# Ten panels with x's two parts in one 512-column product, and memory weights turned a panel later

## What was changed

In the stages `qc`, `gc`, `ga` and `gb2` (ten panels), each `w_hi` tile is multiplied by x's high and low parts in one product of 512 columns, for which the two parts lie in one tile `x_both`; the `w_lo` tile is multiplied by the high part into the first 256 columns of the same bank. Each of a panel's two column tiles has a bank of its own, by the panel's parity. ScalarE copies the second half of the bank to SBUF, VectorE adds the first half to it, and scales the sum by the rows' factors. Besides, `x_weights` and `x_out` of the memory attention stand one panel later in the schedule of stage `qka`, the second pair two panels later.

```diff
--- before.py
+++ after.py
@@ -327,7 +327,7 @@
 
     between([], "vb")
     between([[], [], [], [("x_logits", 0)]], "qc", "gc")
-    between([[("x_weights", 0)], [("x_out", 0), ("x_logits", 1)], [("x_weights", 1)], [("x_out", 1)]], "qka")
+    between([[], [("x_weights", 0)], [("x_out", 0), ("x_logits", 1)], [], [("x_weights", 1)], [("x_out", 1)]], "qka")
     between([[("rope",), ("spatial",)], [], [("rope_turn", 0)], [("rope_turn", 1)]], "va2", "vt")
     between([[("a_logits", 0)], [], [("a_weights", 0)]], "ga")
     between([[("a_out", 0), ("a_logits", 1)], [], [("a_weights", 1)]], "gb2")
@@ -349,6 +349,7 @@
                FIRST["kv"] + 1: ("mem", 0, 1), FIRST["qs"]: ("mem", 2, 3), FIRST["vb"]: ("blk2", 2, 3)}
 INSIDE = {(k, j) for k, *js in TURN_INSIDE.values() for j in js}
 ROWS_AFTER = {FIRST["fb"]: "mix0", FIRST["up0"]: "ffn0", FIRST["up1"]: "ffn1", FIRST["qs"]: "mem", FIRST["vb"] + 1: "blk2"}
+BOTH_PARTS = ("qc", "gc", "ga", "gb2")
 SCHEDULE = schedule()
 POOL_SPLITS = (FIRST["wo0"] + 1,)
 LEVEL_AT = {FIRST["qa"] + i: li for i, li in enumerate(ORDER)}
@@ -385,7 +386,8 @@
             a = shift_of(n, LO_SHIFT)
             return lo_room[n % RING][:, a:a + 2048]
 
-        XH, XL = (fixed(n, [P, KT, T], F32R) for n in ("x_hi", "x_lo"))
+        x_both = fixed("x_both", [P, 2, KT, T], F32R)
+        XH, XL = x_both[:, 0, :, :], x_both[:, 1, :, :]
         h = fixed("h", [P, TT, D])
         xn_at = top[0]
         xn = fixed("xn", [P, TT, D])
@@ -573,6 +575,10 @@
         def pb(n):
 
             return 6 + PANELS[n][1] if PANELS[n][0] == "mk" else 4 + n % 4
+
+        def part_bank(n, c):
+
+            return 6 - 2 * (n % 2) + c
 
         def wide_bank(stage, block, t):
 
@@ -948,6 +954,22 @@
                             turn_inside()
                             if n == FIRST["wo2"]:
                                 y_turn(1, 1)
+                elif stage in BOTH_PARTS:
+                    wv = [w.rearrange("p (k n) -> p k n", k=KT) for w in (wh, wl)]
+                    for c in range(2):
+                        b = part_bank(n, c)
+                        claim(b, ("summed_parts", n, c))
+                        for k in range(KT):
+                            if c == 0:
+                                input_ready(k)
+                                if k == 2 and n - 1 in ROWS_AFTER:
+                                    norm_row(ROWS_AFTER[n - 1])
+                            pe.matmul(bank[b][:, :].rearrange("p (s b h) -> p s b h", s=2, h=2), wv[0][:, k, c * P:(c + 1) * P],
+                                      x_both[:, :, k, :].rearrange("p s (h b) -> p s b h", h=2), start=(k == 0), stop=False, skip_group_check=True)
+                            mm = pe.matmul(bank[b][:, 0:T].rearrange("p (b h) -> p b h", h=2), wv[1][:, k, c * P:(c + 1) * P],
+                                           xh[:, k, :].rearrange("p (h b) -> p b h", h=2), start=False, stop=(k == KT - 1), skip_group_check=True)
+                        if c == 0:
+                            mm.then_inc(*mark("product", ("column0", n)))
                 elif kind == "F":
                     b = pb(n)
                     claim(b, ("ev", n))
@@ -1394,8 +1416,18 @@
                         act.wait_ge(*at(("pe", n) if t else ("tok0", n)))
                         for dst, q in parts_of:
                             act.activation(dst, row_in_order(wide_bank(stage, block, t))[:, q, :], func, scale=rstd[norm][:, t:t + 1]).then_inc(*mark("projected", ("a", n, t), ev))
-                elif kind == "F" and stage in ("qb", "gc", "ga", "gb2"):
-
+                elif kind == "F" and stage in ("qb", *BOTH_PARTS):
+
+                    if stage in BOTH_PARTS:
+                        dst = {"qc": qc, "gc": gc, "ga": ga, "gb2": ubs}[stage]
+                        if stage == "ga" and i == 0:
+                            act.wait_ge(*at(("tr", "rope", 5)))
+                        for c in range(2):
+                            act.wait_ge(*at(("pe", n) if c else ("column0", n)))
+                            rest_part = bank[part_bank(n, c)][:, T:2 * T].rearrange("p (b h) -> p h b", h=2)
+                            act.activation(halves(dst[:, 2 * i + c, :]), rest_part, ACT.Copy).then_inc(*mark("rest_part", ("rest_part", n, c)))
+                        if stage == "qc":
+                            return
                     dst = {"qb": qf, "gc": gc, "ga": ga, "gb2": ubs}[stage][:, c2, :]
                     act.wait_ge(*at(("scaled", n)))
                     act.activation(dst, dst, ACT.Silu).then_inc(*mark("projected", ev))
@@ -1819,6 +1851,16 @@
                         taps(n - 1)
                     if i >= 3:
                         ffn_lo(l, i - 3)
+                elif stage in BOTH_PARTS:
+                    dst = {"qc": qc, "gc": gc, "ga": ga, "gb2": ubs}[stage]
+                    for c in range(2):
+                        dve.wait_ge(*at(("rest_part", n, c)))
+                        v = halves(dst[:, 2 * i + c, :])
+                        dve.tensor_tensor(v, bank[part_bank(n, c)][:, 0:T].rearrange("p (b h) -> p h b", h=2), v, ALU.add).then_inc(*mark("parts_summed", ("summed_parts", n, c)))
+                    dve.wait_ge(*at(("rows", NORM_OF[stage])))
+                    dve.wait_ge(*at(("summed_parts", n, 1)))
+                    event = ev if stage == "qc" else ("scaled", n)
+                    dve.tensor_tensor(dst[:, c2, :], dst[:, c2, :], row2(NORM_OF[stage]), ALU.mult).then_inc(*mark("scaled", event))
                 elif kind == "F":
 
                     dve.wait_ge(*at(("pe", n)))
```

## The program it belongs to

```python
h = rms_norm(x, norm_g[layer])
(qa, ka, va, ga, ub, vb, gb, qc, gc, ma, mb, mc) = split_cols(h @ w_in[layer], IN_SPLITS)
...
out_a = moba_attention(qa, ka, va) * jax.nn.silu(ga)
out_b = gmlp_spatial_gate(ub, vb, gmlp_ln_g[layer], w_spatial[layer], b_spatial[layer]) * jax.nn.silu(gb)
mem_n = rms_norm(mem, mem_norm_g[layer])
out_c = memory_cross_attention(qc, mem_n, w_mem_kv[layer]) * jax.nn.silu(gc)
y = (jax.nn.sigmoid(ma) * (out_a @ w_branch_a[layer])
     + jax.nn.sigmoid(mb) * (out_b @ w_branch_b[layer])
     + jax.nn.sigmoid(mc) * (out_c @ w_branch_c[layer]))
x = x + y @ w_out[layer]
```

## Where the time went without the edit

| what | value |
|---|---|
| median of three runs | 940.18 us (940.09 to 940.27) |
| the profiled execution: time, span | 939.73 us, 938.0 us |
| TensorE busy in the span | 924.8 us (99%), 6182 matmuls |
| VectorE, ScalarE, GpSimd busy | 675.6 us, 576.1 us, 141.9 us |
| granted TensorE clock, mean | 0.998 |
| narrow products of line 968 with x | 3 x 720, 278, 275 and 275 ns each |

### Profiler output for the unedited kernel

One profiled execution on the slowest core, in us unless ns is written; L12 is line 12 of the kernel. 1 busy time (PEld: TensorE's weight loads), 2 busy tenths in 40 slices (PEclk: granted clock), 3 DMA queues, 4 the chain that ended last, 5 costly groups with the idle time before them and its releaser, 6 DMA issues.

```text
span 938.0 us, 15460 instructions
## 1 busy us (share of the span) xinstructions
PE 924.8 (99%) x6182; PEld 853.2 (91%) x6182; DVE 675.6 (72%) x958; ACT 576.1 (61%) x817; POOL 141.9 (15%) x131
## 2 busy tenths in 40 slices
PE   8999999999999999999999999999999999999997
PEld 8988899999988888888999998888988999988886
DVE  5796768989954677986899896467665576874655
ACT  6958866666633676885766664466565475454443
POOL 5203203343320000000233331001000000000011
PEclk9999999999999999999999999999999999999999
DMA  9754267767576555346777655646635553555541
GB/s 295 231 180 158 67 180 204 208 186 203 202 257 238 181 179 179 133 138 180 191 202 203 182 211 193 214 144 220 236 133 178 173 179 136 189 200 195 203 174 49
DMA packets 159655, 173.66 MB, mean 185 GB/s; under 512 B 4126, under 2 KB 120464, under 8 KB 159584
## 3 DMA queue, kind: packets, MB, share of 16 engines
q1 hardware_dynamic: 157248, 167.06, 55.6%
q0 software_dynamic: 2160, 5.41, 1.8%
q10 hardware_dynamic: 176, 0.20, 0.1%
HBM read 171.59 MB, written 1.07 MB: 184 GB/s over the span
## 4 chain that ended last, share of the span: by engine, by line
PE 83%; issue 5%; ACT 5%; DVE 4%; DMA 1%; POOL 1%; POOLq 0%; ACTq 0%; DVEq 0%
PE bank L968 31%; PE bank L939 29%; PE bank L1001 15%; ACT w_hi L1317 2%; PE bank L1032 1%; PE bank L989 1%; DMA w_raw<-in_ab_w_in 1%; PE bank L1106 1%; DVE w_lo L1676 1%; PE bank L1052 1%; ACT le L1435 1%; DVE x_lo L1690 0%; ACT L1435 0%; PE bank L1200 0%; PE bank L1199 0%
## 5 line engine op out<-in xcount | busy, mean ns | idle before, releaser
L1676 DVE TENSOR_TENSOR w_lo<-w_raw,w_hi 128x2048 fp32r<-128x2048 f32 x154 | 351.9, 2289 | 168.6 <-ACT w_hi L1317 168.2
L1317 ACT ACTIVATE w_hi<-w_raw 128x2048 fp32r<-128x2048 f32 x155 | 296.8, 1919 | 215.3 <-PE bank L968 93.0
L968 PE MATMUL bank<-x_hi,w_hi 128*128 128x256 f32 x720 | 200.1, 278 | 0.6 <-DVE w_lo L1682 0.3
L968 PE MATMUL bank<-x_lo,w_hi 128*128 128x256 f32 x720 | 198.0, 275 | 0.0
L968 PE MATMUL bank<-x_hi,w_lo 128*128 128x256 f32 x720 | 198.0, 275 | 0.0
L968 PEld LDWEIGHTS bank<-x_hi,w_hi 128*128 128x128 f32 x720 | 138.2, 192 | 2.1 <-DVE w_lo L1682 0.7
L968 PEld LDWEIGHTS bank<-x_lo,w_hi 128*128 128x128 f32 x720 | 138.2, 192 | 0.1
L968 PEld LDWEIGHTS bank<-x_hi,w_lo 128*128 128x128 f32 x720 | 138.2, 192 | 0.0
L939 PE MATMUL bank<-w_hi,x_hi 128*128 128x512 f32 x348 | 134.5, 386 | 1.6 <-DVE kaT L1840 1.0
L939 PE MATMUL bank<-w_lo,x_hi 128*128 128x512 f32 x348 | 131.9, 379 | 0.0
L939 PE MATMUL bank<-w_hi,x_lo 128*128 128x512 f32 x348 | 131.9, 379 | 0.0
(11 more groups left out here) (373 smaller groups left out, 1466.3 us busy)
## 6 DMA issues: line engine op xcount, KB each, us to landing
w_raw<-in_ffn_up SPq DMA_DIRECT2D x88, 512.0 KB, 5.1
w_raw<-in_w_in SPq DMA_DIRECT2D x35, 1024.0 KB, 5.0
w_raw<-in_ffn_down SPq DMA_DIRECT2D x22, 1024.0 KB, 4.9
w_raw<-in_ab_w_in SPq DMA_DIRECT2D x13, 1024.0 KB, 5.5
w_raw<-in_ple_gate SPq DMA_DIRECT2D x8, 1024.0 KB, 5.0
w_raw<-in_c_w_in SPq DMA_DIRECT2D x6, 1024.0 KB, 5.1
w_raw<-in_ab_w_out SPq DMA_DIRECT2D x4, 1024.0 KB, 4.9
w_raw<-in_w_mem_kv SPq DMA_DIRECT2D x4, 1024.0 KB, 5.5
```

The lines of the kernel that those rows point to most:

```text
L968: mm = pe.matmul(bank[b][:, c * 256:c * 256 + 256].rearrange("p (b h) -> p b h", h=2), wv[w][:, k, c * P:(c + 1) * P], x[:, k, :].rearrang ...
L1317: act.activation(w_hi(n), raw[n % RAW][:, :], ACT.Copy).then_inc(*mark("weights_hi", ("hi", n)))
L1676: dve.tensor_tensor(w_lo(n), raw[n % RAW][:, :], plain(w_hi(n)), ALU.subtract).then_inc(*mark("weights_lo", ("lo", n)))
```

## Timing with the edit

Run time went up by 0.70%.

The change made the kernel slower. The median is 946.77 us (945.49 to 947.22, six runs) against 940.13 us (939.65 to 940.27, six runs) before: a ratio of 1.0070, with an interval of 1.0057 to 1.0082.

The account below looks back on a forecast made before the run. TensorE was taken to bound the stretch; 1.8 us saved (products 1.2, later turn 0.6) against about 2.5 lost made 0.7 us slower, 940.9 us, 8 times in 10 between 938.5 and 942.5.

Parts of the forecast that it names:

- For qc and gc there is room: In stages qc and gc, the longer evictions, finishing each low part about 2 us later, were to cost TensorE nothing.
- The products: On TensorE in ten panels, one wide product replacing two narrow saves about 7.6 ns; 16 per panel make 1.2 us.
- The later turn of the memory weights: Turning the memory weights a panel later was to take away TensorE's 0.6 us wait on the softmax.
- The gates `ga` and `gb2`: Delays add up: 1 to 1.5 us lost at gb2's turned weights, half in ga, half to one at a low part.

## Review

### Why the prediction was wrong

The prediction was 940.9 us, no change, between 938.5 and 942.5; the measured time is 946.77, slower by 6.6 us.

- **The step that failed: "For qc and gc there is room"**, that is, that the longer evictions of these two stages would hold up nothing. The prediction counted what the longer evictions do to ScalarE's and VectorE's queues and left out what they do to a bank. The second `gc` panel is written to banks 4 and 5, and the first panel of the next stage, `qka`, is written to 4 and 5 too. With a softmax and the high part of a later panel before them in ScalarE's queue, the copies and additions emptied the first bank only at 684.9 us; TensorE had finished `gc` at 680.46 and stood idle for 4.52 us. This is the main cause: with the panel in banks 2 and 3 and nothing else altered, the kernel took 939.52 us, 7.25 less.
- **What the idle time cost beyond itself** had no place in the prediction either. For 5.7 us after it the granted clock was 0.50, and the next panel took 8.1 us instead of 5.2. With 38 transposes that nobody reads put into the wait, the panel started no sooner, the clock stayed at 1.00, and the kernel took 944.38 us, 2.4 less.
- **The products: right.** One wide product in place of two narrow ones was to save 7.6 ns. In the trace after the change a wide and a narrow product take 328 ns together, where three narrow ones took 335: 7 ns, about 1.1 us for the ten panels against the 1.2 forecast.
- **The later turn of the memory weights: right in kind, mis-sized.** It was put at 0.6 us, the idle time in the list of waits. With the later turn and a free bank, products as before, the kernel took 938.47 us against 939.87, 1.4 less (0.75 to 2.4 by the interval). The list leaves out most of what the waits cost: from the last product before a row of eight transposes to the first behind it, the kernel before took 1.72 and 1.76 us, and 1.00 each time where no transpose had to wait. The later turn alone gained nothing (940.05 us against 940.11): for 1.4 us TensorE waited for the claim of the same bank.
- **The gates `ga` and `gb2`: right, a little oversized.** The prediction had 0.7 us saved by six panels' products and about 2.5 lost, because the low parts and the turned weights come later behind the longer evictions: 1.8 us net. With the bank freed, wide products in all ten panels took 939.52 us and in `qc` and `gc` alone 938.09, 1.4 us apart, and the traces show the same 1.4 us, where they were forecast: 0.7 saved, and lost 0.4 at the turned weights behind `ga` (half a microsecond forecast), 1.35 behind `gb2` (1 to 1.5) and 0.4 at the low part (half to one).

Put together, with the bank freed the whole change took 939.52 us, within the predicted range; the range failed on one claim of one bank. By the medians that is 0.35 us faster than before, where 0.7 slower was forecast; the difference lies mostly in the later turn, sized 0.8 us too small, and in the gates' loss, 0.4 less than forecast. Its ratio of 0.9994 (0.9985 to 1.0004) also says that the idea as a whole gains nothing that can be measured: `qc`, `gc` and the turn bring 1.8 us, and `ga` and `gb2` give 1.4 of them back.

### What to carry to other kernels

When an eviction gets longer, or a panel takes two banks where it took one, write down for each bank who fills it next, across the border of the stage as well, and compare the time at which it is emptied with the time at which it is wanted; the queues of the evicting engines alone do not show it. The Trainium skill says in "Perfetto Trace Analysis", Optimizing Tensor Performance, that independent groups should rotate through different banks, so that one is evacuated while the next is filled; here the rotation broke at the border of two stages with rules of their own, and that cost 7.25 us. A wait of TensorE listed under "issue" with no releaser is worth a look at who read the bank last; here it was VectorE, 0.11 us before TensorE went on. A long wait costs more than its length when the clock falls behind it: 2.4 us more here. And a claim should name the engine that reads the bank last: in the kernel before, the bank of `gc` was claimed with a gate that does not touch it, and with the weights turned later that cost 1.4 us of waiting.

### What the runs showed of the hardware

TensorE stood idle for 4.52 us, and the granted clock was 0.50 for the 5.72 us behind it. The clock fell also where TensorE did not stand still in one piece. With the turn put back it was idle for 1.94, 0.20 and 1.07 us, with two groups of four transposes in between; the granted clock was 0.98 in that stretch and 0.50 in the 3.15 us behind it. With 38 transposes of 128 columns in the wait the clock stayed at 1.00, there and in the panel behind.

A product of 512 columns and one of 256 behind it take 0.328 us in a run of many, three of 256 take 0.335. A row of eight transposes broken by waits of 0.2 us cost more than the waits listed: 1.5 us for two rows, with 0.6 listed.
